# A decoder layer on eight cores: a bank of its own for one turned pair, a rounding moved forward, and two branch projections split in halves

### What does this kernel compute?

```python
x = layer_norm(ALPHA * x + 0.5 * swiglu_ffn(x, ffn1_w_in, ffn1_w_down), ln1_g, ln1_b)
# hybrid_mixer
c_q, c_kv, k_pe, fq, fk, fv, f_logit, mq, gates = split(x @ w_in)
q  = rope(rms_norm(c_q, mla_q_norm) @ mla_w_uq)           # 8 heads of 64 + 32
kv = rms_norm(c_kv, mla_kv_norm) @ mla_w_ukv              # keys 64, values 64 a head; k_pe turned by rope
o_mla = causal_attention(q, k, v, scale)
o_fox = causal_attention(fq, fk, fv, scale, fcum=cumsum(log_sigmoid(f_logit + b_f)))
o_mem = softmax(mq @ mk.T * scale) @ mv                   # 4 heads, 256 memory tokens
g = sigmoid(gates + b_gate)
mix = (g0 * (o_mla @ w_br_mla) + g1 * (o_fox @ w_br_fox) + g2 * (o_mem @ w_br_mem)) @ w_out
x = layer_norm(ALPHA * x + mix, ln2_g, ln2_b)
x = layer_norm(ALPHA * x + 0.5 * swiglu_ffn(x, ffn2_w_in, ffn2_w_down), ln3_g, ln3_b)
```

### What was edited?

The turned pair 1 goes to bank 5 and no longer waits for the copy of pair 0; `T1` moves ahead of `ssq`, and ScalarE loads the square root's table behind the copy of pair 1. VectorE takes the maximum of pair 1 before it normalises pair 0, and ScalarE rounds the rope block (`kf`) and the first key block (`uK0`) at other steps than VectorE takes their remainders. ScalarE rounds the normed latents (`ckhi`) before it copies the rope block's result, not after it. The step `uK0` moves ahead of `uqF`. `br1` and `br2` are made in two halves of two blocks each, the halves placed among the last pairs, and each block waits only for the output that it reads.

```diff
-STEPS = ["cq", ..., "ckv1", "T0", "ssq", "T1", "fqF",
-         "V0", "ssk", "kf", "uq", "V1", "uqF", "uK0", "uK1", ...
-         ..., "fv_3", "T8", "V6", "br1", "V7", "T9", "V8",
-         "V9", "br2"]
+STEPS = ["cq", ..., "ckv1", "T0", "T1", "ssq", "fqF",
+         "V0", "ssk", "kf", "uq", "V1", "uK0", "uqF", "uK1", ...
+         ..., "fv_3",
+         "br1_0", "V6", "T8", "br1_1", "V7", "T9", "br2_0", "V8", "V9", "br2_1"]
-PREPARE = {"turn3": ("ckv1", 0), "ckv0": ("kf", 0), "L1": ("uK0", 0), ...
+PREPARE = {"turn3": ("ckv1", 0), "ckv0": ("kf", 0), "cqF": ("uK0", 0), ...
+PREPARE_LOW = {st: up_to for st, up_to in PREPARE.items() if st not in ("ckv0", "cqF")} | {"L1": ("uK0", 0)}
...
+        def turned_bank(a):
+            return 5 if a == 1 else 6
...
@@ ScalarE
                 elif st == "kf":
+                    act.wait_ge(ck_n, KKV)
+                    copy(ckhi[:], craw[:]).then_inc(ck_hi, 1)
                     wait_group(act, st)
                     ...
                     copy(kf[R, :], ps[R, bank, :]).then_inc(ev_act, 1)
-                    act.wait_ge(ck_n, KKV)
-                    copy(ckhi[:], craw[:]).then_inc(ck_hi, 1)
...
-                    if a == 1:
-                        load_table(ACT.Sqrt)
                 elif st[0] == "T":
                     ...
-                    copy(probT[:, a % 2, 0:n], ps[:, 6, 0:n]).then_inc(pt_ev, 1)
+                    copy(probT[:, a % 2, 0:n], ps[:, turned_bank(a), 0:n]).then_inc(pt_ev, 1)
+                    if a == 1:
+                        load_table(ACT.Sqrt, 21)
...
@@ VectorE
+            def normalise(a):
+                c, n = slice(a % 2, a % 2 + 1), pair_keys(PAIRS[a][0])
+                dve.wait_ge(ex_done, a + 1)
+                nc.vector.reciprocal(rinv[:, c], rsum[:, c]).then_inc(rc_done, 1)
+                dve.wait_ge(rc_done, a + 1)
+                nc.vector.tensor_scalar(prob[:, a % 2, 0:n], prob[:, a % 2, 0:n], rinv[:, c], None,
+                                        ALU.mult).then_inc(pn_done, 1)
...
                     nc.vector.tensor_reduce(nmax[:, c], src, AX.X, ALU.max, negate=True).then_inc(mx_done, 1)
-                    dve.wait_ge(ex_done, a + 1)
-                    nc.vector.reciprocal(rinv[:, c], rsum[:, c]).then_inc(rc_done, 1)
-                    ...
+                    if a == 1:
+                        normalise(0)
+                    if a:
+                        normalise(a)
-                if st in PREPARE:
-                    lows_through(USED[PREPARE[st][0]] + PREPARE[st][1])
+                if st in PREPARE_LOW:
+                    lows_through(USED[PREPARE_LOW[st][0]] + PREPARE_LOW[st][1])
...
@@ TensorE
+                elif st == "br0":
+                    pe.wait_ge(o_ev, 2)
+                    own_columns(uses_of(st), oT["mem"], NB, bank)
                 elif st[:2] == "br":
-                    i = int(st[2])
-                    pe.wait_ge(o_ev, (2, 6, 10)[i])
-                    own_columns(uses_of(st), oT[("mem", "mla", "fox")[i]], NB, bank)
+                    i, half = int(st[2]), int(st[4])
+                    if half == 0:
+                        free_bank(st[:3])
+                    for k in (2 * half, 2 * half + 1):
+                        pe.wait_ge(o_ev, 2 + 4 * (i - 1) + k + 1)
+                        own_columns(uses_of(st[:3])[k:k + 1], oT[("mem", "mla", "fox")[i]], NB, BANK[st[:3]], k, 4)
...
                     pe.wait_ge(pn_done, a + 1)
-                    if a:
+                    if a >= 2:
                         pe.wait_ge(pt_ev, a)
                     for kb in range(pair_keys(PAIRS[a][0]) // P):
                         cols = slice(kb * P, (kb + 1) * P)
-                        ins = nc.tensor.transpose(ps[:, 6, cols], prob[:, a % 2, cols], ident)
+                        ins = nc.tensor.transpose(ps[:, turned_bank(a), cols], prob[:, a % 2, cols], ident)
```

More of the change, by code:

```diff
@@ L73 @@
 PAIRS = [("mem", 0), ("mem", 1)] + [("mla", p) for p in range(4)] + [("fox", p) for p in range(4)]
-STEPS = ["cq", "mq", "turn2", "g0_0", "mqF", "turn3", "g0_1", "fq", "ckv0", "L0", "cqF", "L1", "ckv1", "T0", "ssq", "T1", "fqF",
[1 row of a table removed]
+STEPS = ["cq", "mq", "turn2", "g0_0", "mqF", "turn3", "g0_1", "fq", "ckv0", "L0", "cqF", "L1", "ckv1", "T0", "T1", "ssq", "fqF",
[1 row of a table added]
          "T2", "L4", "g1_1", "V2", "T3", "L5", "g2_0", "V3", "T4", "g2_1", "V4", "T5", "br0", "V5", "fk0", "fk1",
[2 rows of a table removed]
-PREPARE = {"turn3": ("ckv1", 0), "ckv0": ("kf", 0), "L1": ("uK0", 0), "ssk": ("uK0", 1), "T4": ("fk0", 0), "br0": ("fk1", 0),
[2 rows of a table added]
+PREPARE = {"turn3": ("ckv1", 0), "ckv0": ("kf", 0), "cqF": ("uK0", 0), "ssk": ("uK0", 1), "T4": ("fk0", 0), "br0": ("fk1", 0),
            "fk0": ("fk2", 0), "fk1": ("fk3", 0), "fk2": ("fv_0", 0), "fk3": ("fv_1", 0), "fv_0": ("fv_2", 0),
            "fv_1": ("fv_3", 0)}
+PREPARE_LOW = {st: up_to for st, up_to in PREPARE.items() if st not in ("ckv0", "cqF")} | {"L1": ("uK0", 0)}
 GATE_TANH = {"uV3": 0, "g2_1": 1, "fk1": 2}
 STEP_BLOCKS = {"cq": 4, "mq": 4, "ckv0": 1, "ckv1": 1, "kf": 1, "fq": 4, "uq": KQ, "uK0": KKV}
-STEP_BLOCKS |= {f"fk{j}": 1 for j in range(4)} | {f"fv_{j}": 1 for j in range(4)} | {f"br{i}": 4 for i in range(3)}
+STEP_BLOCKS |= {f"fk{j}": 1 for j in range(4)} | {f"fv_{j}": 1 for j in range(4)} | {f"br{i}_{h}": 2 for i in (1, 2) for h in range(2)}
+STEP_BLOCKS |= {"br0": 4}
 STEP_BLOCKS |= {f"g{i}_{h}": 4 for i in range(3) for h in range(2)}
 BLOCK_ORDER = ([("up1", 2 * NF), ("dn1", NF), ("mk", 4), ("mv", 4)]
-               + [(st, STEP_BLOCKS[st]) for st in STEPS if st in STEP_BLOCKS] + [("out", KD)]
+               + [(st[:3], 4) if st[:2] == "br" else (st, STEP_BLOCKS[st]) for st in STEPS
+                  if st in STEP_BLOCKS and st not in ("br1_1", "br2_1")] + [("out", KD)]
                + [(f"{ab}{j}", KD) for j in range(len(UP2_CHUNKS)) for ab in "ab"] + [("dn2", NF)])
@@ L150, in last_of, with last_of_step @@
     return USED[name] + USES[name] - 1
+def last_of_step(st):
+    return USED[st[:3]] + 2 * int(st[4]) + 1 if st[:2] == "br" and st[3:] else last_of(st)
 WIDTH = {}
@@ L178 @@
         GROUPS += [_s[:2]] if _s[-1] == "0" else []
+    elif _s[:2] == "br":
+        GROUPS += [_s[:3]] if _s[3:] != "_1" else []
     else:
@@ L366, in after @@
         def after(step):
-            return max(last_of(st) for st in STEPS[:STEPS.index(step)] if st in STEP_BLOCKS) + 0.5
+            return max(last_of_step(st) for st in STEPS[:STEPS.index(step)] if st in STEP_BLOCKS) + 0.5
         def named(letter, count, first=0):
@@ L675, in copy, with load_table @@
                 return nc.scalar.activation(dst, src, ACT.Copy, scale=scale)
-            def load_table(func):
-                nc.scalar.activation(unused, small[:, 2:3], func)
+            def load_table(func, column=20):
+                nc.scalar.activation(moments[:, column:column + 1], small[:, 2:3], func)
             R = slice(NOPE, QK_MLA)
@@ L1221, in _ @@
                                             ALU.add).then_inc(ev_vec, 1)
-                elif st[:2] == "br":
+                elif st[:2] == "br" and st[3:] != "_0":
                     i = int(st[2])
@@ L1228, in _ @@
                         dve.wait_ge(mg_v, 1)
-                    wait_group(dve, st)
+                    wait_group(dve, st[:3])
                     dst = branch if i else merged
                     for part, cols in enumerate([slice(0, NB)] if i < 2 else COLUMN_HALVES):
-                        nc.vector.scalar_tensor_tensor(dst[:, cols], gates[:, i, cols], 1.0, ps[:, bank, cols], ALU.add,
+                        nc.vector.scalar_tensor_tensor(dst[:, cols], gates[:, i, cols], 1.0, ps[:, BANK[st[:3]], cols], ALU.add,
                                                        ALU.mult).then_inc(mg_v if i == 2 and part == 0 else ev_vec, 1)
                     if i == 1:
-                        wait_emptied(dve, st)
+                        wait_emptied(dve, st[:3])
                         nc.vector.tensor_tensor(merged[:], merged[:], branch[:], ALU.add).then_inc(mg_v, 1)
@@ L1250, in _ @@
                     nc.vector.tensor_reduce(nmax[:, c], src, AX.X, ALU.max, negate=True).then_inc(mx_done, 1)
-                    dve.wait_ge(ex_done, a + 1)
-                    nc.vector.reciprocal(rinv[:, c], rsum[:, c]).then_inc(rc_done, 1)
-                    dve.wait_ge(rc_done, a + 1)
-                    nc.vector.tensor_scalar(prob[:, a % 2, 0:n], prob[:, a % 2, 0:n], rinv[:, c], None,
-                                            ALU.mult).then_inc(pn_done, 1)
-                if st in PREPARE:
-                    lows_through(USED[PREPARE[st][0]] + PREPARE[st][1])
+                    if a == 1:
[4 more added lines that the diff above has]
+                    lows_through(USED[PREPARE_LOW[st][0]] + PREPARE_LOW[st][1])
             dve.wait_ge(mt_done, 2)
```

### What did one profiled run look like?

How to read it: one execution, slowest core, us unless ns; L and a number is a source line. 1 busy time by engine, 2 the same in 40 slices (tenths; PEclk the granted TensorE clock), 3 DMA queues, 4 the chain that set the end, 5 groups by cost and what they waited for, 6 DMA issues and landing times.

```text
span 625.9 us, 10339 instructions; the slowest of 8 cores (620.7 to 625.9 us)
## 1 busy us (share of the span) xinstructions
PE 605.5 (97%) x3619; PEld 467.1 (75%) x3619; DVE 311.3 (50%) x459; ACT 242.0 (39%) x361; POOL 61.4 (10%) x45
## 2 busy tenths in 40 slices
PE   7999999999999999999999999989999998799995
PEld 5789999999999999888888885567448775333331
DVE  3788977788789887311111168458631341300001
ACT  4546455545465555533333312357333332010010
POOL 0000000000000000364444420001100000100000
PEclk9899999999999999999999999989999999888887
DMA  7692142434132314299930215995699998999950
GB/s 233 203 273 102 58 146 102 135 103 135 69 134 70 136 68 136 73 311 337 322 101 29 77 63 156 298 349 163 199 333 334 332 333 236 325 345 328 339 193 17
DMA packets 38369, 120.43 MB, mean 192 GB/s; under 512 B 4784, under 2 KB 8512, under 8 KB 38320
## 3 DMA queue, kind: packets, MB, share of 16 engines
q1 hardware_dynamic: 36240, 116.72, 56.5%
q0 software_dynamic: 944, 2.40, 1.7%
q10 hardware_dynamic: 1136, 0.66, 0.4%
HBM read 118.96 MB, written 0.26 MB: 190 GB/s over the span
## 4 chain that ended last, share of the span: by engine, by line
PE 93%; DMA 2%; DVE 2%; issue 1%; ACT 1%; POOL 0%; SPq 0%; DVEq 0%; ACTq 0%; POOLq 0%
PE ps L1395 30%; PE ps L1451 19%; PE ps L1342 18%; PE ps L1324 13%; PE ps L1591 4%; DMA raw_first<-weights 2%; PE ps L1381 2%; PE ps L1352 2%; PE ps L1619 1%; PE ps L1568 1%; PE ps L1576 1%; PE ps L1629 1%; PE ps L1458 1%; PE ps L1660 1%; PE ps L1506 0%
## 5 line engine op out<-in xcount | busy, mean ns | idle before, releaser
L1395 PE MATMUL ps<-T_hi,whi 128*128 128x256 f32 x304 | 86.0, 283 | 0.0
L1395 PE MATMUL ps<-T_lo,whi 128*128 128x256 f32 x304 | 86.0, 283 | 0.0
L658 ACT ACTIVATE whi<-raw_s 128x1024 fp32r<-128x1024 f32 x53 | 56.0, 1058 | 31.9 <-PE ps L1395 22.9
L1395 PE MATMUL ps<-xhi,whi 128*128 128x256 f32 x228 | 64.6, 283 | 0.2 <-DVE h L1033 0.2
L1395 PE MATMUL ps<-xlo,whi 128*128 128x256 f32 x228 | 64.5, 283 | 0.0
L1395 PE MATMUL ps<-xhi,wlo_s 128*128 128x256 f32 x216 | 61.1, 283 | 0.0
L941 DVE TENSOR_TENSOR wlo_s<-raw_s,whi 128x1024 fp32r<-128x1024 f32 x42 | 51.3, 1223 | 17.1 <-ACT whi L658 15.5
L1395 PEld LDWEIGHTS ps<-T_hi,whi 128*128 128x128 f32 x304 | 58.4, 192 | 0.0
L1395 PEld LDWEIGHTS ps<-T_lo,whi 128*128 128x128 f32 x304 | 58.4, 192 | 0.0
L951 DVE TENSOR_TENSOR hlo<-h,hhi 128x512 fp32r<-128x512 f32 x22 | 16.0, 726 | 82.6 <-ACT hhi L674 82.6
L1451 PE MATMUL ps<-whi,hhi 128*128 128x512 f32 x176 | 54.6, 391 | 0.7 <-DVE wlo_s L941 0.4
(11 more groups left out here) (360 smaller groups left out, 1210.8 us busy)
## 6 DMA issues: line engine op xcount, KB each, us to landing
raw_s<-weights SPq DMA_DIRECT2D x78, 512.0 KB, 5.2
raw_e<-weights SPq DMA_DIRECT2D x30, 512.0 KB, 13.6
raw_r<-weights SPq DMA_DIRECT2D x24, 512.0 KB, 12.5
raw_x<-weights SPq DMA_DIRECT2D x14, 512.0 KB, 12.0
raw_q<-weights SPq DMA_DIRECT2D x13, 512.0 KB, 14.9
raw_a<-weights SPq DMA_DIRECT2D x9, 512.0 KB, 19.1
raw_h<-weights SPq DMA_DIRECT2D x8, 512.0 KB, 3.5
raw_a<-weights SPq DMA_DIRECT2D x10, 384.0 KB, 11.9
```

Of the source, the lines that this page charges most:

```text
L658: nc.scalar.activation(parts_of(n)[0][:], RAW[raw_place[n]][:], ACT.Copy).then_inc(w_hi, 1)
L1395: ins = mm(zone(bank), w_k, xp[:, k, :], start=fresh and k == 0 and i == 0, stop=k == KD // 2 - 1 and i == 2, skip_group_check=not fresh)
```

### How fast was the old version?

| what | value |
|---|---|
| median of 3 runs | 624.31 us (624.21 to 625.92) |
| the profiled execution | 627.42 us |
| its span, slowest core | 625.9 us (all cores 620.7 to 625.9 us) |
| mean granted TensorE clock of the cores | 0.966 to 0.974 |
| TensorE busy | 605.5 us, 97% |
| VectorE, ScalarE, GpSimd busy | 311.3, 242.0, 61.4 us |
| chain that ended last | TensorE 93%, DMA 2%, VectorE 2%, issue 1%, ScalarE 1% |
| DMA | 120.43 MB, mean 192 GB/s |

### Faster or slower?

Change in run time: -0.63%.

| | before | changed |
|---|---|---|
| median of 26 runs | 629.03 us | 623.04 us |
| ratio of the comparable runs | | 0.9937, 95% interval 0.9911 to 0.9963 |
| spans of the cores, profiled execution | 620.7 to 625.9 us | 615.5 to 619.6 us (cores 0 to 3, 6, 7); 635.0 and 634.4 us (cores 4, 5, at a mean clock of 0.924) |

The change makes the kernel faster by 0.63%, about 3.9 us. In 12 of the 26 runs of the kernel before and 11 of the 26 of the changed one some cores were held at a lower clock and the time was over 1.5% above the fastest, which lifts both medians; the ratio leaves these runs out, and the medians of the others are 625.20 and 621.13 us. The lines of the changed kernel are read on cores 0 and 1.

A forecast was written before the change was run, and what follows sets the result against it. TensorE, working in program order, was taken as the bound; 2.8 + 1.4 + 1.7 = 5.9 us, lowered to 5.3 us because the slowest core's clock may not have fallen, gave 619.0 us, range 616.9 to 621.6.

The forecast's parts named there:

- two places: Waits of TensorE to be won around 417 to 431 us and around 517 to 530 us.
- Three waits in front: Around 417 to 431 us: waits of 1.9, 0.6 and 0.3 us on TensorE should end, 2.8 us.
- The clock, 1.4 us: Behind the 1.9 us wait: time at clock 0.50 and 0.70 loses about 1.4 us; without the wait no fall.
- its sum of 5.9 us: Whole kernel: front waits 2.8, clock 1.4 and half projections 1.7 us, before taking some off to 5.3 us.
- A wait below 1 us for the latents: At the key projections: TensorE comes before the normed latents, a likely new wait below 1 us, left in the range.
- all that is won reaches the end: Behind both places TensorE waits for no weight block, so the whole 5.9 us should reach the end.
- The projections in halves: Around 517 to 530 us: half projections of 1.7 us each cover waits of 0.5, 0.6 and 0.6 us, 1.7 us.
- The strongest way to the other side: Key block's load late before the second exponential: ScalarE stalls, clock falls longer, about 626.5 us; slower in all given 0.02.

The follow-up runs named there:

- the second part alone: Kernel before with only `br1` and `br2` in halves among the last pairs; first MLA logits to output projection 88.6 us on six cores, 90.2 before; no total measured.

### Why the direction was right and the number wrong

**The main cause of the gain.** TensorE is the bound, and the change takes waits from it in two places, as predicted. From the turn of the first memory pair to the first MLA logits it saves 3.0 us on the mean of the cores (25.1 to 22.2), from those logits to the output projection 1.5 us (90.2 to 88.6). With the second part alone the 1.5 us came and the front stayed as it was; with the branch projections put back together the front's gain stayed. On one core in eight the clock fell behind a new wait and took the 1.5 us back, so the mean core gains 3.0 + 1.4 = 4.3 us by the unrounded lengths. The kernel's time, which is that of its slowest core, fell by 3.9 us (ratio 0.9937). The last feed-forward took 80.4 us before and 80.2 changed, so nothing is lost behind the change.

**Three waits in front, 2.8 us foreseen: about right, 2.5 us measured.** The three cores whose clock did not fall took 24.0 to 24.3 us from the turn to the first logits, and the cores of the changed kernel that do not wait for the rope keys take 21.6. The wait of 1.9 us for the copied probabilities and that of 0.6 us for the MLA queries are gone, and the one of 0.3 us for the latents' remainder became 0.5. The cause given for the 1.9 us was right too, ScalarE's backlog of a table load and a rounding. This is the timeline of ScalarE in the kernel before:

```profile
413.68 1.28 ACT L679 ACT_TABLE_LOAD   x1
414.97 0.20 ACT L679 ACTIVATE moments<-cst 128x1 f32<-128x1 f32 x1
415.08 1.04 ACT L658 ACTIVATE whi<-raw_r 128x1024 fp32r<-128x1024 f32 x1
416.02 0.58 ACT L674 ACTIVATE craw<-ps 128x512 f32<-128x512 f32 x1
416.50 0.37 ACT L674 ACTIVATE probT<-ps 128x256 f32<-128x256 f32 x1
```

The turn ended at 414.5 us and its copy began at 416.5. Of the 2.2 us that this stretch got shorter on cores whose clock did not fall (4.87 to 2.69), the bank of its own is worth 1.1 (with both pairs turned in one bank again it took 3.83) and the earlier softmax 0.7 (with VectorE's and ScalarE's softmax work in the old order it took 3.36). With ScalarE rounding the normed latents after the rope block's copies, where it stood before, the first key projection waited 1.6 us instead of 0.5 and came 1.1 us later; from the sum of squares to that projection it was then as long as in the kernel before, 10.7 us. The later table load and the key projection ahead of the queries' transposes were not undone by themselves.

**The clock, 1.4 us: right in size, wrong in number of cores.** From the turn to the first key projection the three cores without a fall took 15.5 us and the five with one 17.0: 1.4 to 1.5 us. With the wait gone no core's clock falls, and it did not fall either with a wait of 0.9 us left there. But the price was read on the slowest core and counted for the kernel: on the mean core it is 1.4 x 5/8 = 0.9 us. The prediction took its sum of 5.9 us down by 0.6 us, to 5.3, because the slowest core need not be one whose clock fell; that was about right.

**New waits: one foreseen, the dearer one missed.** A wait below 1 us for the latents was named and came, 0.5 us, but stood in no term of the sum. The step that failed is that all that is won reaches the end because TensorE waits for no weight block behind these places: another transfer came due, and it stood in the sum at nothing. Behind the shorter front the first MLA logits wait for the keys, 0.4 us for ScalarE's copies, or 0.9 to 2.1 us on four of eight cores for the copy of the turned rope keys, which GpSimd's queue brings into the keys of all heads. In the kernel before it landed 4.7 to 5.3 us behind its issue, and on all eight cores the logits began 0.35 us behind its landing, three of them after a wait of 0.4 to 0.6 us that the slowest core did not show. In the changed kernel it is issued 3.8 us behind two weight loads of 512 KB each instead of 4.9, shares the DMA engines with their rest, and lands in 4.9 to 7.2 us. With those two loads held back until the copy had landed, it took 4.7 to 5.1 us and the wait was 0.4 us on all eight cores. On the core hit hardest the collision cost 1.7 us, and 1.6 us more by a lowered clock behind it (90.2 us to the output projection instead of 88.6), and this was the slowest of the six cores of the profiled execution with a mean clock of 0.97: 619.6 us against 615.5 to 619.3. On the mean core the two took 0.6 + 0.2 us. The Trainium skill, DMA: Bandwidth & Descriptors, section "Issuing engines are not separate DMA queues", says that transfers from different issuing engines end up on the same 16 engines and interleave; the traces agree, with 7.2 us beside 4.7 for the same 512 KB. Why the loads were still under way on some cores and not on others stays open.

**The projections in halves, 1.7 us foreseen: about right, 1.5 measured.** With the halves put back together, but each block still waiting only for its own output, 0.8 us of it stayed; so about half comes from the finer waits, which the prediction did not name, and half from where the halves stand.

**The level.** The number 619.0 us and its range of 616.9 to 621.6 were laid upon 624.31 us, the median of three runs, and 623.04 us lies above them. As a ratio the forecast was 0.9915, inside the measured interval of 0.9911 to 0.9963, and at 0.9937 about three quarters of the forecast gain came. The range did not allow for the kernel before itself coming to 629.03 us over 26 runs, which is no matter of the change. The strongest way to the other side, a late weight block that holds up the second exponential, did not happen: ScalarE rounded that block at 406.9 us (core 0) without a wait.

### What carries over to other kernels?

When a wait of the bounding engine goes, walk down its next waits and ask how much slack each had, on every core: a transfer whose landing already released its user (here the logits 0.35 us behind it) becomes the next wait, and the time it takes is not a constant, since the loads that ran ahead of it now run beside it. Let bulk loads wait for a small transfer that the bound needs soon. Read a fall of the clock on all cores before it is counted, and let each block of a projection wait only for the output that it reads.

### What did the runs show of the hardware?

- The same wait is followed by a lower clock on some cores and not on others. Behind 1.9 us of idle TensorE five of the eight cores of the kernel before fell to 0.50 for some 3 us, and three of eight where only the projections were in halves; behind waits of 2.1 to 2.9 us for the rope keys four of five cores, in three kernels, fell to 0.50 and had a next stretch that was 1.6 to 3.0 us longer (core 1 of the changed kernel is shown below); behind waits of 0.9 to 1.6 us in these stretches none did.

```profile
436.00:438.00 2.00, 2.00 (x6) 1.58 (x7) 1.38 (x2) 0.30 (x1) 0.92 (x2) 0.59 0.57 145
438.00:440.00 2.00, 2.00 (x6) 1.57 (x6) 1.25 (x3) 1.97 (x4) 0.00 (x0) 0.55 0.63 117
```

- The copy of the rope keys, 512 KB, landed in 4.7 to 5.1 us on the eight cores where the weight loads were held back. With two loads issued 4.8 to 4.9 us ahead of it (24 cores, three kernels) it took 4.7 to 5.5 us on all but one, which took 6.5; with the loads 3.7 to 3.8 us ahead (32 cores, four kernels) it took 4.9 to 8.1 us, 5.8 or more on 11 of them.
- A table load takes 1.28 us, and the next activation begins 0.01 us behind it (413.68 + 1.28 and 414.97). The Trainium skill, ScalarE: Activation LUTs, section "What ACT_TABLE_LOAD costs", has 1283 ns for the load, which agrees, and about 1380 ns more for a drain, which this trace does not show; the measurement decides here.
- Between 570 and 590 us, in the second feed-forward, the granted clock was 0.81 on all eight cores in the profiled executions of the kernel before and the changed one. In those of five of the six experiments, made on two chips, it was 1.00 on all eight, and the last stretch took 68 to 73 us instead of 79 to 81. It is not shown that the chip makes the difference: in 11 of 30 recorded runs of the changed kernel, where most cores took 615 us and more at a mean clock of 0.97, some pair of neighbouring cores took 605 to 613 us at 0.98 to 0.995.
